# Residual ends of a fused two-layer decoder trunk: second norm root from folded column sums, residual by channel pairs, modulation tiles placed anew

**Trace summary.** The page is one execution under the profiler, slowest core; times in us unless marked ns, Lnnn a source line. Parts: engine busy times, 40 slices in busy tenths (PEclk is TensorE's granted clock), DMA queues, the critical chain, the costliest instruction groups (busy, mean ns, idle before and its releaser), DMA issues.

```text
span 1018.2 us, 16496 instructions; the slowest of 8 cores (1005.9 to 1018.2 us)
## 1 busy us (share of the span) xinstructions
PE 909.4 (89%) x6616; PEld 837.0 (82%) x6616; DVE 705.1 (69%) x1092; ACT 442.2 (43%) x797; POOL 171.8 (17%) x144
## 2 busy tenths in 40 slices
PE   2189789999999989997999999999997879999896
PEld 1078788888899989987979999999786447999896
DVE  2665465877668778876667776788578625899853
ACT  1144352222313223323446666534355534898762
POOL 0000000000000001210245445411000000255422
PEclk9579899999999999889999999999998559999999
DMA  8886763333378799669916666699525004578670
GB/s 224 243 273 168 204 189 106 104 103 104 100 222 269 231 299 292 209 215 268 327 48 188 186 185 182 195 301 333 195 83 163 21 5 160 168 264 261 229 238 22
DMA packets 58915, 192.88 MB, mean 189 GB/s; under 512 B 6101, under 2 KB 13655, under 8 KB 58583
## 3 DMA queue, kind: packets, MB, share of 16 engines
q1 hardware_dynamic: 48384, 176.18, 54.1%
q10 hardware_dynamic: 10455, 15.65, 6.1%
HBM read 188.08 MB, written 3.73 MB: 188 GB/s over the span
## 4 chain that ended last, share of the span: by engine, by line
PE 45%; DVE 23%; DMA 17%; issue 6%; ACT 6%; POOL 2%; ACTq 1%; SPq 0%; DVEq 0%; POOLq 0%
DMA raw<-in_stream 17%; PE ps L422 11%; PE ps L423 10%; PE ps L424 10%; DVE w_split L1253 8%; DVE raw L1236 4%; ACT w_split L882 3%; PE ps L428 3%; PE ps L429 2%; PE ps L661 2%; PE ps L838 2%; PE ps L461 2%; PE ps L781 1%; POOL w_split L1720 1%; DVE conv L1599 1%
## 5 line engine op out<-in xcount | busy, mean ns | idle before, releaser
L1253 DVE TENSOR_TENSOR w_split<-raw,w_split 128x1024 fp32r<-128x1024 f32 x194 | 248.4, 1285 | 99.6 <-ACT w_split L882 98.9
L882 ACT ACTIVATE w_split<-raw 128x1024 fp32r<-128x1024 f32 x224 | 234.9, 1053 | 158.8 <-DMA raw<-in_stream 113.3
L1236 DVE SCALAR_TENSOR_TENSOR raw<-raw,c_row 128x1024 f32<-128x1024 f32 x112 | 153.5, 1380 | 41.6 <-DMA raw<-in_stream 41.1
L422 PE MATMUL ps<-tokens,w_split 128*128 128x260 f32 (+1 forms) x448 | 148.5, 331 | 33.3 <-DVE w_split L1253 28.6
L423 PE MATMUL ps<-tokens,w_split 128*128 128x260 f32 (+1 forms) x448 | 145.6, 325 | 0.0
L424 PE MATMUL ps<-tokens,w_split 128*128 128x260 f32 (+1 forms) x448 | 145.3, 324 | 0.0
L1720 POOL TENSOR_TENSOR w_split<-raw,w_split 128x1024 fp32r<-128x1024 f32 x30 | 72.5, 2418 | 425.5 <-ACT w_split L882 425.4
L422 PEld LDWEIGHTS ps<-tokens,w_split 128*128 128x128 f32 x448 | 89.0, 199 | 42.3 <-DVE w_split L1253 30.8
L422 PE MATMUL ps<-h_layer,w_split 128*128 128x260 f32 x384 | 109.8, 286 | 1.8 <-POOL h_layer L1739 0.9
L423 PE MATMUL ps<-h_layer,w_split 128*128 128x260 f32 x384 | 108.5, 283 | 0.0
L424 PE MATMUL ps<-h_layer,w_split 128*128 128x260 f32 x384 | 108.5, 283 | 0.0
(11 more groups left out here) (202 smaller groups left out, 2003.1 us busy)
## 6 DMA issues: line engine op xcount, KB each, us to landing
raw<-in_stream SPq DMA_DIRECT2D x328, 512.0 KB, 5.1
raw<-in_xt SPq DMA_DIRECT2D x8, 512.0 KB, 5.8
x_keys<-in_x ACTq DMA_DIRECT2D x2, 1528.0 KB, 10.5
gs_dram<-spare ACTq DMA_DIRECT2D x16, 130.0 KB, 2.7
silu_g<-gs_dram ACTq DMA_DIRECT2D x1, 2080.0 KB, 11.9
x_keys<-in_x ACTq DMA_DIRECT2D x1, 1040.0 KB, 17.1
qtab<-in_qtab ACTq DMA_DIRECT2D x1, 1040.0 KB, 8.9
bias_dram<-bias_row ACTq DMA_DIRECT2D x1, 1040.0 KB, 13.3
```

The lines of the kernel that those rows point to most:

```text
L422: pe.matmul(o, wh, xh, start=first, stop=False)
L882: act.activation(w_r[:, m % NW, 0, :], landed(act, PLACE[m]), ACT.Copy).then_inc(w_hi, 1)
L1236: v.scalar_tensor_tensor(r, r, 1.0, c_row, ALU.mult, ALU.mult, accum_out=mods[:, u:u + 1]).then_inc(unit_used, 1)
L1253: v.tensor_tensor(w_r[:, m % NW, 1, :], landed(v, PLACE[m]), w_r[:, m % NW, 0, :].bitcast(F32), ALU.subtract).then_inc(raw_used, 1)
```

**Old kernel.**

| | us |
|---|---|
| three runs | 1019.15, 1017.01, 1019.72; median 1019.15 |
| the profiled execution, its own time | 1020.02 |
| its span on the slowest core (core 1) | 1018.2 |
| spans of the eight cores | 1005.9 to 1018.2 |
| TensorE busy | 909.4 (89%) |
| VectorE busy | 705.1 (69%) |
| ScalarE busy | 442.2 (43%) |
| GpSimd busy | 171.8 (17%) |
| mean granted TensorE clock, core 1 | 0.935 |

**Computes.**

```python
def rmsnorm(x, g):
    y = x32 * lax.rsqrt(jnp.mean(x32 * x32, axis=-1, keepdims=True) + NORM_EPS)
    return (y * g.astype(jnp.float32)).astype(x.dtype)
def adaln_in(x, g, shift, scale):
    return rmsnorm(x, g) * (1 + scale[:, None, :]) + shift[:, None, :]
...
    mod = c_act @ ada_w[l] + ada_b[l]
    sh_m, sc_m, gt_m, sh_f, sc_f, gt_f = jnp.split(mod, 6, axis=-1)
    ...
    x = x + (1 + gt_m)[:, None, :] * rmsnorm(y, norm_g[l, 1])
    h = adaln_in(x, norm_g[l, 2], sh_f, sc_f)
    y = conv_ffn(h, ffn_w_up[l], ffn_conv_w[l], ffn_conv_b[l], ffn_w_down[l])
    x = x + (1 + gt_f)[:, None, :] * rmsnorm(y, norm_g[l, 3])
```

**Change tried.** Three things are changed.

1. **Roots.** ScalarE makes three results of each y tile: its square, the square of gated y, and gated y. VectorE's new `fold` multiplies x with gated y and, for tiles 1 to 6, adds all three (y y, Y Y, x Y) into tile 0 in one instruction of 3x260 columns. TensorE sums columns only at the end (`column_sums`, `y_means`): the folded sums and the last tile. The second root's mean comes from the formula above, by four instructions on 65 partitions; the mean of x x is carried on in `x_mean`. `y_squares`, `x_squares`, ScalarE's squares of x and the channel reduction (L1276) go.
2. **Residual.** y times root and x plus y go by pairs of channel tiles (128x520) instead of fours; the last two pairs go in between the `scaled` and `shifted` of the next input. The next weight tile's `feed` moves from between the two roots to behind the first next input. Of `keep_clock` the one of 3 behind the first spread stays, ahead of the second; the one ahead of the first spread goes (except at end 3), and 2 stand at the end.
3. **Units.** In the key stage 3 instead of 2 at each of six places; 5 instead of 14 in the output projection; 11 new in the up projection of the first FFN; 12 instead of 20 in its down projection.

```diff
 for _h in range(1, RH):
-    UNITS_BEFORE[N_K + 2 * _h + 1] = 2
-    UNITS_BEFORE[N_K + 2 * _h + 2] = 2
+    UNITS_BEFORE[N_K + 2 * _h + 1] = 3
+    UNITS_BEFORE[N_K + 2 * _h + 2] = 3
 for _d in range(3, KT):
     UNITS_BEFORE[N_XT + _d] = 5
 for _i in range(14):
     UNITS_BEFORE[N_V + _i + 3] = 1
+for _i in range(5):
     UNITS_BEFORE[N_OUT + _i + 3] = 1
-for _i in range(20):
+for _i in range(11):
+    UNITS_BEFORE[N_UP0 + 4 * _i + 1] = 1
+for _i in range(12):
     UNITS_BEFORE[N_DOWN0 + 1 + _i] = 1
...
         pe.matmul(bank(5)[:, 0:3 * P], ident, tab[:, 0:3 * P], start=True, stop=True)
-def y_squares(end, d):
+def column_sums(q, x, parts, start=False, stop=False):
+    for j in range(parts):
+        at = COLUMNS + 4 * q + j
+        last = pe.matmul(bank(4 if q else 7)[0:QB, at:at + 1], x[:, QB * j:QB * j + QB], mean_d[:, 0:1],
+                         start=start and j == 0, stop=stop and j == parts - 1)
+    return last
+def y_means(end):
     n_tok = ENDS[end][3]
-    pe.wait_ge(y_out, KT * end + d + 1)
-    last = mean_columns(sq[:, :, 0:n_tok], [d], bank(6)[:, COLUMNS + n_tok // QB * d:])
-    if d == KT - 1:
-        last.then_inc(ms_turned, 1)
+    parts = n_tok // QB
+    qs = (0,) if end == 3 else (0, 1, 2)
+    pe.wait_ge(sums_set, end + 1)
+    for q in qs:
+        column_sums(q, sums[:, q, 0], parts, start=q < 2)
+    pe.wait_ge(y_sqd, KT * end + KT)
+    column_sums(0, sums[:, 0, KT - 1], parts, stop=True).then_inc(ms_turned, 1)
+    if end == 3:
+        pe.wait_ge(y_out, KT * end + KT)
         keep_clock(3)
-        root_spread(n_tok, n_tok // QB, bank(6))
-        if end < 3:
-            keep_clock(n_tok * 6 // W)
-def x_squares(end):
-    n_tok = ENDS[end][3]
-    for half in range(2):
-        pe.wait_ge(x_sq, 2 * end + half + 1)
-        last = mean_columns(sq[:, :, 0:n_tok], range(4 * half, 4 * half + 4),
-                            bank(7)[:, COLUMNS + n_tok // QB * half:])
-    last.then_inc(ms_turned, 1)
+        root_spread(n_tok, parts, bank(6))
+        return
+    pe.wait_ge(y_out, KT * end + KT)
+    column_sums(1, sums[:, 1, KT - 1], parts)
+    pe.wait_ge(xy_set, end + 1)
+    column_sums(2, sums[:, 2, KT - 1], parts, stop=True).then_inc(xy_turned, 1)
+    root_spread(n_tok, parts, bank(6))
     keep_clock(3)
-    root_spread(n_tok, n_tok // QB, bank(7))
-    keep_clock(3)
+    root_spread(n_tok, parts, bank(7))
+    keep_clock(2)
 pe.wait_ge(o_out, 4 * RH)
...
         root_spread(W, W // QB, bank(7))
-    if 11 <= i:
-        y_squares(0, i - 11)
-        if i == 15:
-            for done in (5, 6):
-                y_squares(0, done)
-y_squares(0, KT - 1)
-x_squares(0)
+y_means(0)
 def first_pieces(n, h0, product):
...
     if end < 2:
-        act.activation(yg[:, d, 0:n_tok], bank(b)[:, 0:n_tok], ACT.Copy, scale=gvec[:, d:d + 1])
-        act.activation(sq[:, d, 0:n_tok], bank(b)[:, 0:n_tok], ACT.Square).then_inc(y_out, 1)
+        act.activation(sums[:, 0, d, 0:n_tok], bank(b)[:, 0:n_tok], ACT.Square).then_inc(y_sqd, 1)
+        act.activation(sums[:, 1, d, 0:n_tok], bank(b)[:, 0:n_tok], ACT.Square, scale=gvec[:, d:d + 1])
+        act.activation(yg[:, d, 0:n_tok], bank(b)[:, 0:n_tok], ACT.Copy, scale=gvec[:, d:d + 1]).then_inc(y_out, 1)
     else:
         lo_half(b)
         if end == 2:
             feed(N_WO + d + 3)
         act.wait_ge(y_sum, KT * (end - 2) + d + 1)
-        act.activation(sq[:, d, 0:n_tok], yg[:, d, 0:n_tok], ACT.Square)
+        act.activation(sums[:, 0, d, 0:n_tok], yg[:, d, 0:n_tok], ACT.Square).then_inc(y_sqd, 1)
+        if end == 2:
+            act.activation(sums[:, 1, d, 0:n_tok], yg[:, d, 0:n_tok], ACT.Square, scale=gvec[:, d:d + 1])
         act.activation(yg[:, d, 0:n_tok], yg[:, d, 0:n_tok], ACT.Copy, scale=gvec[:, d:d + 1]).then_inc(y_out, 1)
 def boundary(end):
-    _, _, c0, n_tok = ENDS[end]
-    for half in range(2):
-        act.wait_ge(x_new, 2 * end + half + 1)
-        if half == 0:
-            act.wait_ge(ms_turned, ROOT_ENDS + 2 * end + 1)
-        ks = slice(4 * half, 4 * half + 4)
-        act.activation(sq[:, ks, 0:n_tok], xw[:, ks, c0:c0 + n_tok], ACT.Square).then_inc(x_sq, 1)
     if end < 3:
...
             feed(N_K + 2 * h + 2)
-        units(2)
+        units(3)
 weighted_lo(0, 0)
...
     gain(gvec, name, g_at).then_inc(gate_ready, 1)
+def fold(end, d):
+    _, _, c0, n_tok = ENDS[end]
+    v.wait_ge(y_out, KT * end + d + 1)
+    if end < 3:
+        xy = v.tensor_tensor(sums[:, 2, d, 0:n_tok], xw[:, d, c0:c0 + n_tok], yg[:, d, 0:n_tok], ALU.mult)
+        if d == KT - 1:
+            xy.then_inc(xy_set, 1)
+        else:
+            link(xy)
+    if 0 < d < KT - 1:
+        qs = slice(0, 1 if end == 3 else 3)
+        add = v.tensor_tensor(sums[:, qs, 0, 0:n_tok], sums[:, qs, 0, 0:n_tok], sums[:, qs, d, 0:n_tok], ALU.add)
+        if d == KT - 2:
+            add.then_inc(sums_set, 1)
+        else:
+            link(add)
 def boundary(end):
     _, _, c0, n_tok = ENDS[end]
-    if end == 0:
-        v.wait_ge(xw_in, 16)
     rs1, rs2 = bank(6)[:, 0:n_tok], bank(7)[:, 0:n_tok]
     parts = n_tok // QB
-    root_diagonal(n_tok, parts, bank(6)[:, COLUMNS:COLUMNS + KT * parts], scale=1.0)
+    def columns(q):
+        return bank(4 if q else 7)[0:QB, COLUMNS + 4 * q:COLUMNS + 4 * q + parts]
+    ms, rs, tmp_col, x_ms = (c[0:QB, 0:parts] for c in (ms_col, rs_col, ms_tmp, x_mean[:, 4 - parts:]))
+    def diagonal():
+        rooted[0] += 1
+        v.wait_ge(rs_ready, rooted[0])
+        v.tensor_tensor(ms_diag[0:QB, 0:n_tok].rearrange("p (j c) -> p j c", j=parts),
+                        ident[0:QB, 0:QB].unsqueeze(1).to_broadcast([QB, parts, QB]),
+                        rs.unsqueeze(2).to_broadcast([QB, parts, QB]), ALU.mult).then_inc(rs_diag, 1)
+    v.wait_ge(ms_turned, RH + end + 3)
+    v.tensor_scalar(ms, columns(0), 1.0, EPS, ALU.mult, ALU.add).then_inc(ms_ready, 1)
+    if end < 3:
+        fold(end, KT - 1)
+    diagonal()
+    if end < 3:
+        v.wait_ge(xy_turned, end + 1)
+        link(v.tensor_tensor(tmp_col, columns(1), rs, ALU.mult))
+        link(v.scalar_tensor_tensor(tmp_col, columns(2), 2.0, tmp_col, ALU.mult, ALU.add))
+        link(v.tensor_tensor(tmp_col, tmp_col, rs, ALU.mult))
+        v.tensor_tensor(x_ms, x_ms, tmp_col, ALU.add).then_inc(ms_ready, 1)
+    scaled_by_root = [0] * 4
+    def rooted_y(p):
+        ks = slice(2 * p, 2 * p + 2)
+        scaled_by_root[p] = mark(v.tensor_tensor(yg[:, ks, 0:n_tok], yg[:, ks, 0:n_tok], along(rs1, 2), ALU.mult))
+    def x_sum(p):
+        ks = slice(2 * p, 2 * p + 2)
+        v.wait_ge(vector_own, scaled_by_root[p])
+        ins = v.tensor_tensor(xw[:, ks, c0:c0 + n_tok], xw[:, ks, c0:c0 + n_tok], yg[:, ks, 0:n_tok], ALU.add)
+        if end < 3:
+            link(ins)
+        elif p % 2 == 1:
+            ins.then_inc(x_new, 1)
     v.wait_ge(rs_spread, rooted[0])
-    for ks in (slice(0, 4), slice(4, 8)):
-        link(v.tensor_tensor(yg[:, ks, 0:n_tok], yg[:, ks, 0:n_tok], along(rs1, 4), ALU.mult))
-        v.tensor_tensor(xw[:, ks, c0:c0 + n_tok], xw[:, ks, c0:c0 + n_tok], yg[:, ks, 0:n_tok],
-                        ALU.add).then_inc(x_new, 1)
     if end == 3:
+        for p in range(4):
+            rooted_y(p)
+            x_sum(p)
         return
-    feed(N_AFTER[end] + 2)
+    rooted_y(0)
     for gv, (scale, g_at, *_) in zip((amul, amul2), NEXTS[end]):
         link(gain(gv, scale, g_at))
-    root_diagonal(n_tok, parts, bank(7)[:, COLUMNS:COLUMNS + 2 * parts], scale=1.0)
+    x_sum(0)
+    diagonal()
+    rooted_y(1)
+    x_sum(1)
     v.wait_ge(rs_spread, rooted[0])
...
                                        ALU.add, ALU.subtract).then_inc(h_lo, 1)
-        for k in range(KT + 1):
+        for p in range(4 if i == 0 else 0):
+            scaled(2 * p)
+            scaled(2 * p + 1)
+            if p < 2:
+                rooted_y(p + 2)
+            if masked:
+                shifted(2 * p)
+                shifted(2 * p + 1)
+            elif p == 3:
+                feed(N_AFTER[end] + 2)
+            if not masked:
+                shifted(2 * p)
+                shifted(2 * p + 1)
+            if p < 2:
+                x_sum(p + 2)
+            if masked and p == 3:
+                feed(N_AFTER[end] + 2)
+        for k in range(KT + 1 if i == 1 else 0):
             if k < KT:
                 scaled(k)
             if k > 0:
                 shifted(k - 1)
-            if i == 1 and k in (2, 5):
+            if k in (2, 5):
                 feed(N_AFTER[end] + 3 + k // 5)
...
         gated_lo(RH - 1)
+    if i == 8:
+        v.wait_ge(xw_in, 16)
+    if i >= 8 and OUT_ORDER[i - 2][1] == 1:
+        fold(0, OUT_ORDER[i - 2][0])
+fold(0, KT - 2)
 boundary(0)
...
     gate(end)
-    taken = 0
+    taken, folded = 0, 0
     for i in range(FT):
         while end == 3 and taken < KT and FT * taken + FT - 1 < KT * i:
             halves_added(yg[:, taken, 0:OWN], y_ready(3, taken)[2], y_sum)
             taken += 1
```

(8 more changed lines are left out.)

46 lines of the change are left out of this document (21 added, 25 removed).

**Forecast.** TensorE's other work and waits for weights' low parts bound the stages, chains bound the ends. Terms 2.6+2.0+0.8+1.4+3.5+4.2+0+1.8 make 16.3 us off the profiled 1020.0: 1004 us, range 996 to 1013.

**After the run.** The kernel now needs 0.92% less time.

Four runs of the changed kernel: 1008.4 to 1011.5 us, median 1009.8. Beside them on the same chip the kernel before: median 1019.4. Ratio 0.9908, 95% interval [0.9885, 0.9932]: faster by 9.7 us (1019.4 - 1009.8), by the interval 6.9 to 11.7. That time also lies where rivals (b), (c) and (d) had put it, 1008 to 1011, so the stages have to tell which mechanism it was. The profiled execution took 1011.5 us, its slowest core was core 0, span 1009.7.

A forecast was written before the change was run, and what follows sets the result against it.

The forecast's parts named there:

- (b): Up projection: GpSimd's subtraction holds the units, costing 6 us, 1010; at most 1013 if folds are held too; chance 0.10.
- (c): Weight waits are single-transfer latency and stay, or key stage gives back 7 us: 1008 to 1011; 0.14 with (d).
- (d): Ends not shortened, as TensorE gets the second mean no earlier; 0.8 and 4.2 lost: 1009; chance 0.14 with (c).
- Output projection, 2.6 + 2.0: Output projection: three waits for weights' low parts go, 2.6 us; four tiles' column sums between weight tiles go, 2.0 us.
- End 0, 0.8: End 0: 15.1 less 6.75 to `scaled`, 2.8 for pairs and 4.7 for late folded sums: 0.8 us gained.
- 32 rows before and 32 after ...: nothing: Column sums behind the last matmul: 32 rows before the change and 32 after, so no cost or gain.
- Down projection, 1.4 + 3.5: First down projection: last two waits for weights' low parts go, 1.4 us; seven tiles' column sums go, 3.5 us.
- End 1, 4.2: End 1: 16.7 less 6.9, 2.8 and 1.6, plus 1.2 for the weight's low part: 4.2 us gained.
- End 2, 0: End 2, 130 tokens: 10.2 less 5.4, 1.8 and 2.3 leaves 0.7, put at 0 us gained.
- Last down projection, 1.8: Last down projection: seven tiles' column sums between weight tiles go, 1.8 us gained.
- Key and up stage, 0: Key stage takes 6 more units, up projection 11, at cost 0; key stage bounds 0 and 7 us.
- (a): Folds are no burden and the clock holds: end 0 gives 4.7 more, end 2 2.3, clock 2: 995; chance 0.13.

The follow-up runs named there:

- Both halves of the change: Against the kernel before: new unit places with old ends, 0.9973; new ends with old unit places, 0.9985.
- the experiment on the clock: Changed kernel with six idle matmuls ahead of the wait for the folded sums at ends 0 and 2: 0.9883 of the kernel before.
- the faster of the first two combinations: Changed kernel, folds ahead, idle matmuls before sums, first down projection's units spread, no GpSimd in the last; up projection's first unit not moved later: 0.9743 of before, 994.9 us.

**Why the prediction was right, and where it was wrong.**

- **Output projection, 2.6 + 2.0.** No wait for `w_split` is left behind 478 us, and the sums are gone. The mean over cores gained 3.4, not 4.6: the waits were sized on core 1, whose stage of 65.1 us was 1.7 above the mean of eight. Both halves of the change are needed for it (64.9 and 61.5 alone).
- **End 0, 0.8.** Measured -0.9 (1.7 gained up to the first product, 2.6 lost in the up projection). The folded sums 4.64 us late and 2.8 for the pairs (2.6 measured) hold, and so does, near enough, the stretch to `scaled` (7.1 in the mean of eight cores). The step that failed is "32 rows before and 32 after ...: nothing": with the clock at 0.50 it is 3.72 us from the first of the 32 ahead of the mean to the mean, instead of 2.11. The text had expected that clock and priced it at the idle matmuls alone.
- **Down projection, 1.4 + 3.5.** 2.4. The step that failed is "of those of the down projection I count the last two"; they are gone, but three new ones, 2.5 us in sum, stand in the first half, where the units still do. That TensorE, without the sums, got ahead of the weights there is argued; that the units in a row are a cause is shown, by spreading them and putting them back. With the units spread the whole 4.7 is there.
- **End 1, 4.2.** 3.6 (6.9 gained, 3.4 lost behind it). The sums come 0.87 us late, as forecast, and the first mean is read 2.09 us behind the first of them, no later than at full clock. The step that failed is the clock behind it: the text expected 0.50 at ends 0 and 2 alone, but it fell here too, the idle matmuls took 3.97 us, and from the mean to `scaled` 7.5 us passed in the mean of eight cores, not 6.9. Core 0, window and TensorE's timeline:

```profile
721.00:722.00 1.00, 0.85 (x9) 0.76 (x8) 0.51 (x2) 0.00 (x0) 0.45 (x1) 0.50 0.00 0
```

```profile
723.00 3.97 PE L666 MATMUL ps<-tab 128*128 128x384 f32 x6
```

- **End 2, 0.** -1.1: 1.6 gained in the output projection, 0.9 lost at the end and 1.9 behind it (the pairs, 1.8 predicted). Two terms of it were too small, both by the half clock: the mean came 3.3 later than before, not 2.3, as it is read 1.95 us behind the first of the sums (1.1 with the idle matmuls of the experiment on the clock ahead of them), and from it to `scaled` 6.5 us passed, not 5.4, since the idle matmuls took 4.05 us. What is left for the folds, 2.4, is near the 2.3 forecast. TensorE's standstill of 5.41 us ahead of the sums, in the row below, stands nowhere in the prediction; it holds those 2.4 and the 1.6 by which the output projection ended sooner.

```profile
844.00 2.97 PE L672 MATMUL ps<-tab,squares 128*65 128x1 f32 x24 [5.41 <-DVE squares L1525]
...
847.85 4.05 PE L666 MATMUL ps<-tab 128*128 128x384 f32 x6
```

- **Last down projection, 1.8.** -0.4. The sums are worth 1.3; the step that failed is the silence on folds there. They collide with GpSimd's low parts, 1.4 us at the same clock, and the clock fell deeper on five cores. In the prediction this collision was rival (b), for other places (whose second sum is off: 6 us and as much again is 1016, not 1013).
- **Key and up stage, 0.** From the first product of queries and keys to that of the last block the key stage takes 84.0 us in the mean of eight cores, before and after; on cores 0 and 1 it got 1.2 and 1.4 longer, with one wait for `w_split` of 0.72 and 0.85 us. The up projection takes 131.75 us with the old places of the units as with the new, and its units took 1.22 us each. So (b) was right that units and GpSimd would meet there (the last section has it), but GpSimd waited, and TensorE did not. The half of (c) on the key stage falls. Its other half, that the waits are latency of single transfers, falls too: they stayed in the down projection, but went when the same units were spread.
- **(a)** had its time from folds without a burden. Put ahead of the low parts they gave 6.6 of the 9 us that lie between the forecast and (a), from a higher start: 1005.2 us. A wait of 3.18 us stayed at end 0, so they are less of a burden there but not none.
- **(d)** has its outcome at end 0, which is not shortened if the stage behind it is counted in, but its mechanism is not what happened. VectorE has the second mean 10.7 us behind the last product on every core, where it was 13.0 to 14.5; at end 1 it is 5.3 to 5.5 and was 12.8 to 15.0. VectorE's timeline, core 1 before (the last product is at 503.56) and core 0 after (it ended at 498.06):

```profile
517.23 0.16 DVE L1276 TENSOR_REDUCE small<-ps 65x4 f32<-65x8 f32 x1
```

```profile
508.76 0.16 DVE L1558 TENSOR_TENSOR small<-small 65x4 f32<-65x4 f32 x1
```

The sizes in sum: 16.3 less 1.2, 1.7, 2.5, 0.6, 1.1, 2.2 and 0.5 (end 3) is 6.5. The other 3.5 of the 9.9 measured between the traces came ahead of the output projection, where the prediction had nothing, and no more than some 1.4 of them can be put down to the units. That is luck: without them the forecast of 1004 would have been missed by more. The range held; the mechanisms of end 1 and the output projection held in the main, while three terms failed: the sums and idle matmuls at half clock, the first half of the down projection, and the folds in the last one.

**What to carry to other kernels.**

When work leaves the busy engine, ask of each stage what bounds it next before the gain is booked: here sums on TensorE and waits for weights lay one over the other, and only the removal of both paid. Moved work should not stand in the list behind work that is needed later than it; the same folds ahead of the low parts were worth 6.6 us. Where a new VectorE instruction with two SBUF inputs meets GpSimd's, the meeting has a price (1.4 us of a stage here), and cores that take one of a few times are to be compared at the same granted clock: here five of eight cores had lost twice the clock, which made the stage 1 us longer by itself.

**What the runs showed of the hardware.**

- GpSimd's subtraction, a tensor_tensor with two SBUF inputs (2.40 us), holds a VectorE one that begins after it until its end: 0.97 became 3.09 us, 0.30 became 2.50, both 0.15 us short of the two one after the other. It goes the other way too. Up projection of the changed kernel, VectorE, then GpSimd:

```profile
558.75 1.22 DVE L1249 TENSOR_TENSOR w_split<-raw,w_split 128x1024 fp32r<-128x1024 f32 x1
```

```profile
558.98 1.60 POOL L1836 TENSOR_TENSOR conv<-conv 128x260 f32<-128x260 f32 x1 [2.14 <-DVE conv L1676]
```

  GpSimd's product takes 0.75 us when alone and ended here 0.6 behind VectorE's low part, begun first. In the whole stage its mean rose from 832 to 1664 ns with the change, 16.7 of the 27.7 us more of GpSimd; the other product of that size has most of the rest. The new places of the units do it: it is so with the units alone and not with the ends alone. It cost nothing, as the stage is 131.75 us either way. The Trainium skill (SBUF — State Buffer, SBUF: two separate sides) says that whichever of the two starts first has the shared ports for its whole instruction while the other fully blocks; the trace agrees with it in both directions.
- The granted clock fell from 1.00 to 0.50 some 2 us behind the first of the one-column matmuls, with TensorE shown busy from the first of them on, and four rows of idle matmuls and a wait of 0.74 us ahead of them. At end 1 of the changed kernel it fell behind them too, between 1.7 and 4.2 us behind the first on the eight cores. 20 of their rows pass in a microsecond at 1.00 and 11 at 0.50.
- One and the same wait of 2.73 us is followed by a fall of the clock on some cores and not on others. In the faster of the first two combinations the stage takes 46.45 us on five cores and 47.95 on three. With the units in a row seven cores took 46.45 and one, whose clock lost twice as much, 49.15.
